# Moving the modulation row's additions between the stages of a two-layer mixer block

### Which function is being tuned?

```python
for l in range(DEPTH):
    mod = c_act @ w_ada[l] + b_ada[l]
    shift, scale, gate = jnp.split(mod, 3, axis=-1)
    h = _layernorm(x) * (1.0 + scale[:, None, :]) + shift[:, None, :]
    p = h @ w_in[l]
    u_f, z_f, cq, ckv, k_r, z_a = jnp.split(p, split_pts, axis=-1)
    y_f = _fourier_mix(u_f, w_fmix[l]) * jax.nn.silu(z_f)
    # q, k_nope, k_rope, v from cq, ckv, k_r, with rms norms and a rotary embedding
    y_a = _mla_attention(q_nope, q_rope, k_nope, k_rope, v) * jax.nn.silu(z_a)
    y = jnp.concatenate([y_f, y_a], axis=-1) @ w_out[l]
    x = _layernorm(DEEPNORM_ALPHA * x + gate[:, None, :] * y, ln_g[l], ln_b[l])
```

### What was edited?

The 48 chunks stay as they are, as does each one's engine. VectorE's additions of layer 0 stand elsewhere: before, four in the early chunks and first groups, four in groups 4 to 7, one behind them, eight in the heads (one each, ahead of the softmax's maximum) and seven in the output projection. After it, one behind the first three groups, four in groups 4 to 7, eleven in the heads (one in each ahead of the splits, and a second ahead of the maximum in heads 0, 3 and 5) and eight in the output projection. TensorE's first addition stands one chunk later, others by a chunk or so, and the last moves from chunk 11 to the first quarter of the last four chunks. The row sums, the gate's load and two waits move with them.

```diff
--- before.py
+++ after.py
@@ -86,11 +86,12 @@
 LAT_ORDER = (4, 5, 0, 1, 2, 3)
 
 
-PE_ADDS = tuple(L_FOUR + i for i in (6, 8, 9, 10, 11, 12, 13, 14, 15)) \
-    + tuple(L_HEAD + i for i in (1, 3, 4, 5, 7, 8, 10, 11, 12, 14, 15)) \
-    + tuple(L_OUT + i for i in (3, 6, 9, 11))
+PE_ADDS = tuple(L_FOUR + i for i in (7, 9, 10, 11, 12, 13, 14, 15)) \
+    + tuple(L_HEAD + i for i in (1, 3, 4, 5, 7, 8, 9, 11, 12, 13, 14, 15)) \
+    + tuple(L_OUT + i for i in (3, 6, 9, 12))
 PE_BEFORE = {i: i - 2 for i in range(2, 21)} | {i: i - 1 for i in range(21, 24)}
-W_ADDS = (0, 2, 4, 5, 7, 8, 10)
+DVE_HEADS = ((10, 12), (14,), (16,), (18, 20), (22,), (24, 26), (28,), (30,))
+W_ADDS = (0, 2, 3, 5, 6, 8, 9, 11)
 R_GATE, R_LNG, R_LNB, R_MIX, R_MLP = 0, DEPTH, 2 * DEPTH, 3 * DEPTH, 3 * DEPTH + 1
 
 
@@ -437,7 +438,7 @@
             for i in range(1, 3 * KT // 2):
                 pool.wait_ge(ada_step, i)
                 weights(2 * i, 0)
-                if i == KT + 1:
+                if i == KT:
                     pool.wait_ge(ada_pe, 20)
                     row(grow[:, :], R_GATE, grow_in)
 
@@ -653,10 +654,6 @@
             def ada_add(n):
 
                 r = 2 + n // KT
-                if n == 1:
-                    pe.wait_ge(ln_var, NORM["lat0"] + 1)
-                if n == KT + 1:
-                    pe.wait_ge(lat_y, 6)
                 if n == 2 * KT + 1:
                     pe.wait_ge(row_in, 9)
                 i = n // 2
@@ -824,6 +821,8 @@
                 group_u(3)
                 seq_dft(1)
                 to_tokens(2)
+                if l == 0:
+                    pe.wait_ge(ln_var, NORM["lat0"] + 1)
                 group_z(3)
                 seq_dft(2)
                 to_tokens(3)
@@ -832,8 +831,6 @@
                     seq_dft(q - 1)
                     group_z(q)
                     to_tokens(q)
-                if l == 0:
-                    finish_rows(2)
 
                 pe.wait_ge(lat_l, 6 * (l + 1))
                 pe.matmul(bank(4), pairs, sc[:, 3 * T:4 * T], start=True, stop=True).then_inc(kr_sum, 1)
@@ -889,8 +886,6 @@
                     project(h, first)
                     if l == 0:
                         later(L_HEAD + 2 * h)
-                        if h == HEADS - 1:
-                            finish_rows(3)
                     if first:
                         seq_dft(GROUPS - 1)
                     half(g + 1, 0)
@@ -914,6 +909,10 @@
                     o.then_inc(s_ps, 1)
                     if l == 0:
                         later(L_HEAD + 2 * h + 1)
+                        if h == 1:
+                            finish_rows(2)
+                        if h == HEADS - 1:
+                            finish_rows(3)
                     if not first:
                         attend(h - 1, second)
 
@@ -1893,13 +1892,7 @@
                     sub_hi(y_lo[:, bass.ds(t * T, T)], sc[:, 2 * T:3 * T], y_hi[:, bass.ds(t * T, T)])\
                         .then_inc(y_l, 1)
 
-                def ada_early(n):
-
-                    if l == 0:
-                        add_ada(n, 0, n // 2, 2 if n == 0 else 0)
-
                 early(10)
-                ada_early(0)
                 gate(0, bank(1))
                 ve.wait_ge(uk_h, l + 1)
                 sub_hi(kept_lo, bank(0, 0, 2 * T), kept_hi).then_inc(uk_l, 1)
@@ -1907,7 +1900,6 @@
                 gate(1, bank(1, T), kept_z)
                 cw(0)
                 cw(1)
-                ada_early(2)
                 early(12)
                 u_part(0, lat_ps(LAT))
                 ve.tensor_tensor(sc[:, 3 * T:4 * T], lat_ps(LAT - 1), rope[:, :], ALU.mult).then_inc(kr_rot, 1)
@@ -1935,19 +1927,19 @@
                 rs_parts = [(rs[:, 0:T], bank(7), QT * P), (rs[:, T:2 * T], bank(7, T), CT * P)]
                 for (part, whole, count), o in zip(rs_parts, (own.link, lambda ins: ins.then_inc(ln_var, 1))):
                     o(ve.tensor_scalar(part, whole, 1.0 / count, 1e-6, ALU.mult, ALU.add))
-                ada_early(4)
                 early(L_DFT + 3)
                 y_first(1, kept_z)
                 y_rest(1)
                 t_part(2)
                 u_part(3, bank(0))
-                ada_early(6)
                 y_first(2)
                 ve.wait_ge(y_mul, 16 * l + 3)
                 gate(3, bank(1))
                 early(L_DFT + 4)
                 y_rest(2)
                 t_part(3)
+                if l == 0:
+                    add_ada(0, 0, 0, 2)
 
                 def latents(tiles_):
 
@@ -1978,7 +1970,7 @@
                         n = 3 * KT + 2 * (q - 4)
                         add_ada(n, 0, n - KT * 3 // 2, 5 if q == 4 else 0)
                     else:
-                        ada_early(2 * q)
+                        add_ada(2 * (q - 3), 0, q - 3)
                     early(g + 2)
                     y_first(q - 1)
                     y_rest(q - 1)
@@ -1998,8 +1990,6 @@
                 sub_hi(kr_lo, bank(4), kr_hi).then_inc(kr_l, 1)
                 y_first(GROUPS - 1)
                 y_rest(GROUPS - 1)
-                if l == 0:
-                    add_ada(KT, 0, KT // 2, 3)
 
 
                 def turned(h):
@@ -2017,6 +2007,9 @@
                     sub_hi(qr_lo, sc[:, 3 * T:4 * T], qr_hi).then_inc(q_l, 1)
                     if l:
                         add_ada(7 * KT // 2 + h, h % 2, 2 * KT + h)
+                    else:
+                        n = DVE_HEADS[h][0]
+                        add_ada(n, 0, n // 2, 3 if n == KT else 0)
                     split(g + 2, slot_of(g0), halves=(0,))
                     if not first:
                         turned(h - 1)
@@ -2033,8 +2026,8 @@
                     if not first:
                         y_rest(GROUPS + h - 1)
                     if l == 0:
-                        n = KT + 2 + 2 * h
-                        add_ada(n, 0, n // 2, 4 if n == 2 * KT else 0)
+                        for n in DVE_HEADS[h][1:]:
+                            add_ada(n, 0, n // 2)
 
                     ve.wait_ge(s_ps, 8 * l + h + 1)
                     own.link(ve.tensor_reduce(stat[:, 0:2], bank(5, 0, 2 * T).rearrange("p (q k) -> p q k", q=2),
@@ -2102,8 +2095,8 @@
                 def ada_in_w_out(c):
 
                     if l == 0 and c in W_ADDS:
-                        n = 2 * KT + 2 + 2 * W_ADDS.index(c)
-                        add_ada(n, 0, n // 2)
+                        n = 2 * KT + 2 * W_ADDS.index(c)
+                        add_ada(n, 0, n // 2, 4 if n == 2 * KT else 0)
 
                 for c in range(11):
                     if c > 1:
@@ -2118,6 +2111,7 @@
                     if c and c % 4 == 0:
                         z_block(c // 4 - 1, 1)
                 last_split(g + 12, 1, False)
+                ada_in_w_out(11)
                 z_block(2, 0)
                 z_block(2, 1)
                 last_split(g + 12, 2, False)
```

### What did one profiled run look like?

One profiled execution on the slowest core, in us unless ns is written; L12 is line 12 of the kernel. 1 busy time (PEld: TensorE's weight loads), 2 busy tenths in 40 slices (PEclk: granted clock), 3 DMA queues, 4 the chain that ended last, 5 costly groups with the idle time before them and its releaser, 6 DMA issues.

```text
span 2149.8 us, 36903 instructions
## 1 busy us (share of the span) xinstructions
PE 2055.6 (96%) x14348; PEld 1867.8 (87%) x14348; DVE 1385.9 (64%) x1911; ACT 933.6 (43%) x1389; POOL 26.5 (1%) x53
## 2 busy tenths in 40 slices
PE   5999999998999999899997999999999999999998
PEld 2788888778999987799997999889889989989986
DVE  5467677686588867888896555555555555545555
ACT  2354355344535544433344334444434434434443
POOL 0000000000000000000000000000000000000000
PEclk8999999999999999899998999999999999999999
DMA  9988877864567655344543555535555555555553
GB/s 369 403 339 313 315 286 277 310 254 177 194 241 258 226 196 179 120 178 177 187 162 137 179 192 178 202 149 184 190 194 183 187 195 188 183 195 192 179 196 137
DMA packets 64208, 462.30 MB, mean 215 GB/s; under 512 B 7120, under 2 KB 7632, under 8 KB 8176
## 3 DMA queue, kind: packets, MB, share of 16 engines
q1 hardware_dynamic: 57152, 410.49, 52.1%
q0 software_dynamic: 6960, 50.46, 6.2%
HBM read 458.83 MB, written 2.10 MB: 214 GB/s over the span
## 4 chain that ended last, share of the span: by engine, by line
PE 67%; DVE 8%; ACT 2%; issue 1%; DVEq 0%; ACTq 0%
PE ps L471 22%; PE ps L472 22%; PE ps L473 22%; DVE w_lo L1625 3%; DVE area L1661 1%; ACT w_hi L1108 1%; PE ps L513 1%; DVE st L1645 1%; ACT sc L1358 0%; ACT sc L1364 0%; DVE X L2091 0%; DVE grow L2188 0%; DVE area L2188 0%; DVE csil L2040 0%; PE ps L699 0%
## 5 line engine op out<-in xcount | busy, mean ns | idle before, releaser
L1625 DVE TENSOR_TENSOR w_lo<-raw,w_hi 128x1024 fp32r<-128x1024 f32 x642 | 758.5, 1222 | 411.0 <-ACT w_hi L1108 407.5
L471 PE MATMUL ps<-a_hi,w_lo 128*128 128x256 f32 (+1 forms) x2912 | 830.9, 285 | 12.7 <-DVE w_lo L1625 6.8
L1108 ACT CAST w_hi<-raw 128x1024 fp32r<-128x1024 f32 (+1 forms) x642 | 641.1, 1047 | 457.8 <-PE ps L473 449.3
L472 PE MATMUL ps<-a_lo,w_hi 128*128 128x256 f32 (+1 forms) x2912 | 826.4, 284 | 0.0
L473 PE MATMUL ps<-a_hi,w_hi 128*128 128x256 f32 (+1 forms) x2912 | 825.1, 283 | 0.0
L471 PEld LDWEIGHTS ps<-a_hi,w_lo 128*128 128x128 f32 x2912 | 554.9, 191 | 40.7 <-issue 32.2
L473 PEld LDWEIGHTS ps<-a_hi,w_hi 128*128 128x128 f32 x2912 | 554.8, 191 | 0.0
L472 PEld LDWEIGHTS ps<-a_lo,w_hi 128*128 128x128 f32 x2912 | 552.4, 190 | 0.8 <-issue 0.5
L471 PE MATMUL ps<-w_hi,y_lo 128*128 128x512 f32 x720 | 283.3, 394 | 4.0 <-DVE st L1645 2.6
L472 PE MATMUL ps<-w_lo,y_hi 128*128 128x512 f32 x720 | 281.4, 391 | 0.0
L473 PE MATMUL ps<-w_hi,y_hi 128*128 128x512 f32 x720 | 281.2, 391 | 0.0
(11 more groups left out here) (274 smaller groups left out, 2068.8 us busy)
## 6 DMA issues: line engine op xcount, KB each, us to landing
raw<-in_stream SPq DMA_DIRECT2D x331, 1024.0 KB, 4.8
area<-in_ada SPq DMA_DIRECT2D x46, 1024.0 KB, 7.4
area<-in_ada POOLq DMA_DIRECT2D x40, 1024.0 KB, 5.2
grow<-in_ada SPq DMA_DIRECT2D x10, 1024.0 KB, 6.1
grow<-in_rows POOLq DMA_DIRECT2D x4, 1024.0 KB, 6.5
area<-in_rows POOLq DMA_DIRECT2D x4, 1024.0 KB, 5.1
X<-in_x SPq DMA_DIRECT2D x1, 2048.0 KB, 9.5
out<-X SPq DMA_DIRECT2D x4, 512.0 KB, 2.6
```

The costliest lines, as they stand in the source:

```text
L471: pe.matmul(o, w[1], a[0], start=first, stop=False, skip_group_check=shared)
L472: pe.matmul(o, w[0], a[1], start=False, stop=False, skip_group_check=shared)
L1108: ac.copy(to, raw[:, bass.ds((g % RAW) * CH + h * n, n)]).then_inc(hi_ready, 1)
L1625: ve.tensor_tensor(to, raw[:, bass.ds((g % RAW) * CH + h * n, n)], hi.bitcast(F32), ALU.subtract).then_inc(lo_ready, 1)
```

### How fast was the old version?

| | before |
|---|---|
| device time, median of 3 (lowest to highest) | 2151.75 us (2151.68 to 2155.3) |
| the profiled execution's own time | 2151.68 us |
| its span | 2149.8 us |
| TensorE matmul busy | 2055.6 us, 96% |
| TensorE weight load busy | 1867.8 us, 87% |
| VectorE busy | 1385.9 us, 64% |
| ScalarE busy | 933.6 us, 43% |
| mean share of the DMA queue with the streams | 52.1% |
| one VectorE addition (L1661) | 2345 ns |
| one 512-column product (L471, `ps<-w_hi,y_lo`) | 394 ns |

### What happened to the run time?

The kernel now needs 0.77% more time.

The changed kernel takes 2169.6 us (median of 4 runs, 2168.93 to 2170.41), the kernel before 2152.61 us in the same comparison (2151.68 to 2155.3): a ratio of 1.0077, 95% interval 1.0059 to 1.0095. The change costs 17 us. The profiled execution took 2166.54 us and has a span of 2164.7 us, 14.9 us more than before.

The account below looks back on a forecast made before the run. The prediction took TensorE, nearly dense, to bound the layer; 3 us gained in the heads and 1 us lost in the output projection gave -2 us, about 2150 us, range 2146 to 2154.

Parts of the forecast that it names:

- What bounds the stretch: Whole layer: TensorE bounds it and is nearly dense, so only what it waits for can be won.
- Nothing from the early part: Start of the layer: four additions leave VectorE, expected gain nothing; one split behind them waited for ScalarE's cast.
- The gain in the heads: Heads: additions ahead of the splits bring the softmax's maximum 1.5 to 2 us earlier in five heads; 3 us gained.
- a low part that might hold up the next product: Heads: the later low part of the transposed probabilities may delay the next product; no separate size given.
- the strongest way to the other side: Paired additions wait for weights, delaying splits; late bias row; layer's end moves 4 us, heads win nothing; 2156 us; slower 0.13.
- a late bias row: Layer's end: the norm's bias row, loaded after TensorE's last addition, lands beyond its slack of some 2.5 us.
- The output projection and the norm: Layer's end: about 1 us lost to the bias row and to waits for the closer additions' weights.

### Why was the prediction wrong?

The cause first: the changed kernel is 17 us slower (2169.6 against 2152.6 us) because VectorE's additions stand too close for their one buffer. An addition cannot start before the 1 MB load that follows the previous addition has landed; in the heads behind a head with two additions it was wanted 4.7 us after the previous one ended, and its load took 8.2 to 9.4 us from issue to landing. With only the three additions that waited there freed of their loads, everything else as changed, the kernel took 2152.66 us, level with the kernel before (ratio 1.0002).

- **What bounds the stretch: right.** The prediction said that TensorE is dense and that only its waits count. Nearly all of the change's cost is read from TensorE's waits and the clock behind them.
- **Nothing from the early part: right as far as the trace goes.** The prediction expected nothing from taking four additions out of the first chunks. Head 0's softmax came 3.2 us earlier; 1.2 us of that stood there before any moved addition, and a TensorE addition and a row's sum, about 1 us each, had moved to behind that point.
- **The gain in the heads: right in mechanism and size, but not in the sum that it entered.** The prediction counted on 3 us of TensorE's 5.1 us of waits for the softmax, because an addition ahead of the splits fills gaps of VectorE. The waits fell to 1.1 us, 0.6 us each in two of the heads with two additions, which were forecast to keep theirs. With the reload taken out of the way in three heads, the stretch from head 0's to head 7's exponential took 108.2 us instead of 111.6, 3.4 us less; its output projection and norm were longer than before (116.6 against 113.9 us) and took most of that back. With the same placing put alone into the kernel before it took 107.3 us.
- **The step that failed: the heads had no term for the reload.** The prediction gave heads 0, 3 and 5 a second addition and held back 2.1 of the 5.1 us of waits, for the waits that these heads keep and for a low part that might hold up the next product. It did not ask when the next head's addition, now at the front, could have its weights. The trace of before had both numbers. An addition in a head ended at 297.4 us, and the new place lay at about 302.1 us, 4.7 us later, behind this last low part of the rotary part:

```profile
301.65 0.41 DVE L1645 TENSOR_TENSOR st<-sc,st 128x256 fp32r<-128x256 f32 x1
```

The reload is issued 0.3 us after an addition and landed 8.2 us after its issue, by the median of the stretch from 262 to 366 us (5.5 to 8.5 us). By the median the weights come about 4 us too late, in each of three heads, and that is what came: VectorE waited 4.06, 4.99 and 3.81 us there, and TensorE 2.1 (1.4 of them in the row sum), 4.9 and 3.7 us behind it, 10.8 us in all. The prediction did name additions in pairs that wait for their weights and delay the splits, as the strongest way to the other side. But it priced that, together with a late bias row, as 4 us at the layer's end and heads that win nothing, 2156 us in all; a loss in the heads it did not have.
- **The second part of the loss, a third of it, had no term either: the clock.** Behind each wait TensorE ran at half clock (1.2 instead of 2.4 GHz) for a while. In the heads it came to 13.6 us by the trace's record of the granted clock, of which some 12.4 us (3.4, 5.9 and 3.1 us) lay behind the ends of the waits. Products of 256 columns start every 0.21 us there instead of every 0.12 us, so 12.4 us do the work of 7.1 us: 5.3 us lost. Together 10.8 + 5.3 = 16.1 us, and the heads of the changed kernel took 124.9 us, 16.7 us more than with the three additions freed (108.2 us). By the rule of the Trainium skill, "TensorE: Matmul & The Clock Gate", section "HAM oscillation — how this bites in real kernels", that the penalty is half of the throttled time, the estimate would be 6.8 us for the 13.6 us; the rows say 5.3 us.
- **The output projection and the norm: too small a term.** The prediction gave 1 us for the bias row and for waits on the closer additions' weights there. The stretch from head 7's exponential to layer 1 took 3.1 us more. The bias row cost nothing: the root behind it still waited 2.94 us for VectorE. The cause was again the reload, as far as it is separated: VectorE waited up to 5.3 us ahead of an addition there, and TensorE 4.4 us for the split behind the last ones. With four more additions freed of their loads the kernel took 2144.42 us, 8.2 us less than with three, and TensorE's wait fell to 0.5 us; ScalarE's wait for the weight stream fell there too, by 3.8 us.
- **The sum and the range.** The prediction of 2150 us and its range up to 2154 us came from a gain that was there and from a cost left out, of about 17 us in the heads.

How long the load takes depends on when it is issued. The three late loads took 8.5, 9.4 and 8.2 us; of the six others issued between 262 and 366 us five took 5.0 to 5.1 us and one 7.0 us. With only the head's addition moved to the front in the kernel before, the reloads of heads 0 to 6 took 5.0 to 5.6 us. The Trainium skill, "DMA: Bandwidth & Descriptors", section "Anatomy of one DMA — SWDGE (gpsimd) path", fits 2 us plus the bytes over 436 GB/s to a load; for 1 MB that is an estimate of 4.4 us. The quick loads are near it, the late ones take about twice as long. The same page, "Issuing engines are not separate DMA queues", says that DMAs started by different engines run on the same 16 DMA engines and interleave. The trace fits that: beside the late load issued at 312.75 us, two 1 MB loads of SyncE's queue, issued at 309.89 and 312.03 us, took 7.3 and 9.8 us, and the mean DMA share was 0.79 to 0.81 under the three late loads against 0.68 to 0.75 under the five quick ones. That the sharing makes the load late is not shown by a run of its own.

### What carries over to other kernels?

Work that is moved into another engine's gaps takes its operands' reload with it: before an addition is moved closer to the one before it, lay the distance between the end of one and the new place of the next beside the time from issue to landing that the trace shows for that very load in that very stretch, and take its long values, not its median alone. Where a buffer is single, the even spacing is what hides the load; here two additions in one head and one at the front of the next gave up more than the gaps were worth. And where an in-order engine waits at the front of its list, price all that stands behind it, not the moved instruction.

### What did the runs show of the hardware?

Waits of TensorE of several us cost half as much again as their length. Waits of 2.1 (in two pieces), 4.9 and 3.7 us in the heads, 10.8 us in all, came with 13.6 us at half clock, nearly all of it behind them, which cost another 5.3 us; the kernel whose three additions were freed of their loads had neither. Five waits of 0.6 to 1.6 us for the softmax in the kernel before, between 240 and 374 us, left the mean granted clock of that stretch at 1.00. For the long waits, a forecast that counts their length alone was too low.

A 1 MB load into the same buffer, on the same queue, took 5.0 to 9.4 us within one stretch of 120 us of the changed kernel.
